# Expert layers of a hybrid encoder: a 128-row fold and transposes, rests of the hidden taken by TensorE, and side work set in every second chunk

## What was changed

Six things are done. (1) The fold multiplies 128 rows (the upper 64 of the second operand set to zero once) where it multiplied 64. (2) The light transposes turn all 128 rows. (3) The rest of the turned hidden is made in the accumulator: after the first half of gate and up, TensorE adds minus the identity times the head, and ScalarE copies what is left, which now releases down; VectorE no longer subtracts. (4) ScalarE splits unit 3c + 6 ahead of that copy. (5) The side work of the expert layer is given to other chunks, those whose down is heavy. (6) The turned selections have four buffers, and each accumulator bank is waited for by its own last use.

```diff
-TURN_SEL = {9: 0, 10: 1}
+SELECT = {2: 1, 10: 2}
+GATHER.update({13: [(2, 0), (2, 1)], 15: [(2, 2), (2, 3)], 17: [(2, 4), (2, 5)], 18: [(2, 6), (2, 7)]})
+TURN_SEL, WEIGH = {6: 0, 8: 1}, {9: 0}
 for _n in range(1, PAIRS):
+    _at = START[2 * _n]
+    TURN_SEL.update({_at - 2: 2 * _n, _at: 2 * _n + 1})
+    WEIGH[_at + 7] = _n
     if _n + 2 < len(SETS):
+        SELECT[_at + 8] = _n + 2
+        _at = END[2 * _n - 1] + 1
+        GATHER.update({_at: [(_n + 2, 0), (_n + 2, 1)], _at + 10: [(_n + 2, 6), (_n + 2, 7)]})
+        GATHER.update({_at + 2 * _k - 2: [(_n + 2, _k)] for _k in range(2, 6)})
-SCATTER = {END[_e] + 2 + _b: (_e, _b) for _e in range(EXPERTS - 2) for _b in range(BLOCKS)}
+SCATTER = {END[_e] + 2 + _e % 2 + 2 * _b: (_e, _b) for _e in range(EXPERTS - 2) for _b in range(BLOCKS)}
...
-        lower_half = order_tile("lower_half", [HALF_CAP, 2 * FC], F32R)
+        lower_half = order_tile("lower_half", [P, 2 * FC], F32R)
-        ident_r = sb("ident_r", [HALF_CAP, HALF_CAP], F32R)
+        ident_r = sb("ident_r", [P, HALF_CAP], F32R)
...
+            def hT_left_over(again, c):
+                g = CHUNK_MOE + again * MOE_CHUNKS + c
+                n = HALF_CAP if light(again, c) else CAP
+                dst = turned_light(g)[:, :, HALF_CAP:CAP] if light(again, c) else turned_rest(g)[:, :, 0:CAP]
+                act.wait_ge(hT_left, again * MOE_CHUNKS + c + 1)
+                act.activation(dst, ps[:, 1, :].rearrange("p (k s) -> p k s", k=2)[:, :, 0:n], ACT.Copy
+                               ).then_inc(hT_ready, 1)
...
                         hT_heads(g0 + c, 1, 1)
+                    if c < MOE_CHUNKS - 2:
+                        split(k0 + 3 * c + 6)
+                    hT_left_over(again, c)
...
                     if c < MOE_CHUNKS - 2:
-                        split(k0 + 3 * c + 6)
                         split(k0 + 3 * c + 7)
...
-            def hT_light_rests(g):
-                dve.wait_ge(hT_h, g + 1)
-                dve.tensor_tensor(turned_light(g)[:, :, HALF_CAP:CAP],
-                                  ps[:, 1, :].rearrange("p (k s) -> p k s", k=2)[:, :, 0:HALF_CAP],
-                                  turned_light(g)[:, :, 0:HALF_CAP].bitcast(F32), ALU.subtract).then_inc(hT_ready, 1)
...
+            def turn_hidden_heavy(g):
                 pe.wait_ge(hid_ready, gated_count(g))
                 for f in range(2):
+                    last = pe.matmul(ps[:, 1, f * SEQ:f * SEQ + P], hid[:, 0, f * P:(f + 1) * P], ident[:, :],
+                                     is_transpose=True, start=(f == 0), stop=False, skip_group_check=True)
                 last.then_inc(hT_ps, 1)
+            def subtract_heads(g, n):
+                pe.wait_ge(hT_h, g + 1)
+                pe.matmul(ps[:, 1, :].rearrange("p (k s) -> p k s", k=2)[:, :, 0:n], minus_ident[:, :],
+                          turned_head(g)[:, :, 0:n], start=False, stop=True, skip_group_check=True
+                          ).then_inc(hT_left, 1)
...
+                            if half == 0:
+                                subtract_heads(g0 + c, HALF_CAP if light(again, c) else CAP)
```

More of the change, by code:

```diff
@@ L78 @@
 END = [ORDER.index((_e, EXPERT_CHUNKS - 1)) for _e in range(EXPERTS)]
-TURN_SEL = {9: 0, 10: 1}
+SELECT = {2: 1, 10: 2}
+GATHER = {3: [(1, 0), (1, 1), (1, 2)], 4: [(1, 3), (1, 4), (1, 5)], 5: [(1, 6), (1, 7)]}
+GATHER.update({13: [(2, 0), (2, 1)], 15: [(2, 2), (2, 3)], 17: [(2, 4), (2, 5)], 18: [(2, 6), (2, 7)]})
+TURN_SEL, WEIGH = {6: 0, 8: 1}, {9: 0}
 for _n in range(1, PAIRS):
[L82 to L89, removed]
+    _at = START[2 * _n]
+    TURN_SEL.update({_at - 2: 2 * _n, _at: 2 * _n + 1})
+    WEIGH[_at + 7] = _n
     if _n + 2 < len(SETS):
-        SELECT[_at + 1] = _n + 2
-        for _k in range(0, KD, 2):
-            GATHER[_at + 2 + _k // 2] = [(_n + 2, _k), (_n + 2, _k + 1)]
+        SELECT[_at + 8] = _n + 2
+        _at = END[2 * _n - 1] + 1
+        GATHER.update({_at: [(_n + 2, 0), (_n + 2, 1)], _at + 10: [(_n + 2, 6), (_n + 2, 7)]})
+        GATHER.update({_at + 2 * _k - 2: [(_n + 2, _k)] for _k in range(2, 6)})
 TOKENS = {10: 0, 11: 1}
 BLOCKS = 2 * TT
-SCATTER = {END[_e] + 2 + _b: (_e, _b) for _e in range(EXPERTS - 2) for _b in range(BLOCKS)}
+SCATTER = {END[_e] + 2 + _e % 2 + 2 * _b: (_e, _b) for _e in range(EXPERTS - 2) for _b in range(BLOCKS)}
 CLOSE = {END[EXPERTS - 2] + 2 + _n: divmod(_n, 2) for _n in range(BLOCKS)}
@@ L271, in build @@
         head5 = sb("head5", [P, UNIT], F32R)
-        selT = sb("selT", [P, 2, SEQ], F32R)
+        selT = sb("selT", [P, 4, SEQ], F32R)
+        minus_ident = sb("minus_ident", [P, P], F32R)
         xg_sum = sb("xg_sum", [P, KD, 2 * CAP], at=xT_rest_at)
@@ L314, in build @@
         scattered, added, returned = sem("scattered"), sem("added"), sem("returned")
+        lower_cleared = sem("lower_cleared")
+        hT_left = sem("hT_left")
         ident_rounded, lower_taken, folded = sem("ident_rounded"), sem("lower_taken"), sem("folded")
@@ L343, in piece_bank, with block_bank @@
             return (6, 7, 4, 5)[k % 4] if s == 1 else 6 + k % 2
+        def block_bank(b):
+            return 7 - b % 2
+        last_use, prior = {}, {}
+        for c in range(MOE_CHUNKS):
+            uses = [(block_bank(SCATTER[c][1]), "block", SCATTER[c])] if c in SCATTER else []
+            uses += [(6, "turn", (TURN_SEL[c],))] if c in TURN_SEL else []
+            uses += [(7, "weigh", (WEIGH[c],))] if c in WEIGH else []
+            uses += [(piece_bank(*piece), "piece", piece) for piece in GATHER.get(c, ())]
+            for bank, kind, which in uses:
+                prior[kind, which] = last_use.get(bank)
+                last_use[bank] = kind, which
         def gathered(again, s, k):
@@ L683, in silu_light @@
                     act.wait_ge(count_taken, 1)
-                act.activation(lower_half[:, :], ps[HALF_CAP:P, 0, :], ACT.Copy).then_inc(lower_taken, 1)
+                act.activation(lower_half[HALF_CAP:P, :], ps[HALF_CAP:P, 0, :], ACT.Copy).then_inc(lower_taken, 1)
                 act.wait_ge(folded, light_count(c))
@@ L892, in take_selT @@
                 act.wait_ge(selT_ps, again * EXPERTS + e + 1)
-                act.activation(selT[:, e % 2, :], ps[:, 6, 0:SEQ], ACT.Copy).then_inc(selT_ready, 1)
+                act.activation(selT[:, e % 4, :], ps[:, 6, 0:SEQ], ACT.Copy).then_inc(selT_ready, 1)
             def experts(again):
@@ L996, in _ @@
             act.activation(esd[:, 0, 0:1], gap[:, 0, 1:2], ACT.Silu)
-            act.activation(ident_r[:, :], ident[0:HALF_CAP, 0:HALF_CAP], ACT.Copy).then_inc(ident_rounded, 1)
+            act.activation(ident_r[:, :], ident[:, HALF_CAP:P], ACT.Copy).then_inc(ident_rounded, 1)
+            act.activation(minus_ident[:, :], ident[:, :], ACT.Copy, scale=-1.0).then_inc(ident_rounded, 1)
             more = experts(0)
@@ L1514, in add_tokens @@
                 dve.wait_ge(scattered, again * ADDS + BLOCKS * e + b + 1)
-                dve.tensor_tensor(xa[:, i, cols], ps[:, 6 + b % 2, :], xa[:, i, cols], ALU.add).then_inc(added, 1)
+                dve.tensor_tensor(xa[:, i, cols], ps[:, block_bank(b), :], xa[:, i, cols], ALU.add).then_inc(added, 1)
             def take_back():
@@ L1548, in experts @@
                     counts()
+                    dve.memset(lower_half[0:HALF_CAP, :].bitcast(F32), 0.0).then_inc(lower_cleared, 1)
                     weights()
@@ L1555, in experts @@
                         split(k0 + 3 * c + 4)
[L1556 to L1559, removed]
                     if c - 1 in WEIGH:
@@ L1889, in fold @@
             def fold(c):
+                pe.wait_ge(lower_cleared, 1)
                 pe.wait_ge(lower_taken, light_count(c))
@@ L1893, in fold @@
                           skip_group_check=True).then_inc(folded, 1)
-            def turn_hidden_light(g):
+            def turn_hidden_heavy(g):
                 pe.wait_ge(hid_ready, gated_count(g))
                 for f in range(2):
-                    last = pe.transpose(ps[:, 1, f * SEQ:f * SEQ + HALF_CAP], hid[0:HALF_CAP, 0, f * P:(f + 1) * P],
-                                        ident[0:HALF_CAP, 0:HALF_CAP])
+                    last = pe.matmul(ps[:, 1, f * SEQ:f * SEQ + P], hid[:, 0, f * P:(f + 1) * P], ident[:, :],
+                                     is_transpose=True, start=(f == 0), stop=False, skip_group_check=True)
                 last.then_inc(hT_ps, 1)
+            def subtract_heads(g, n):
[3 more added lines that the diff above has]
+                          ).then_inc(hT_left, 1)
             def turn_hidden(g, banks, bank):
@@ L2038, in pieces_done, with bank_free @@
                     pe.wait_ge(xg_gained_act, gained_act_of(again, s, k))
+            def bank_free(again, kind, *which):
+                earlier = prior[kind, which]
+                if earlier is None:
+                    if again:
+                        pieces_done(again, 0)
+                    return
+                kind, which = earlier
```

(37 more changed lines are left out.)

## The program it belongs to

```python
def moe_swiglu(x, router_w, w_gate, w_up, w_down):
    logits = (xf @ router_w).astype(jnp.float32)
    top_vals, top_idx = lax.top_k(logits, TOP_K)
    top_w = jax.nn.softmax(top_vals, axis=-1)
    comb = jnp.sum(jax.nn.one_hot(top_idx, N_EXPERTS) * top_w[..., None], axis=1)
    for e in range(N_EXPERTS):
        ye = swiglu(xf, w_gate[e], w_up[e], w_down[e])   # (silu(x @ w_gate) * (x @ w_up)) @ w_down
        out = out + comb[:, e:e + 1] * ye
```

## Where the time went without the edit

| | |
|---|---|
| measured, median of 3 | 1319.97 us |
| profiled execution, its own time | 1320.72 us |
| its span | 1318.9 us |
| busy over the span: PE, DVE, ACT | 1272.7, 1137.3, 967.0 us |
| split of a unit: ACT head, DVE rest, mean (500 to 1240 us) | 1914, 2278 ns |
| issue to issue of 512-column matmuls in a run | 0.23 us |
| 256-column matmul (gathering), mean (500 to 1240 us) | 282 ns |
| 700 to 800 us: PE, DVE, ACT busy; DMA | 99.17, 94.86, 82.87 us; 392 GB/s |
| 600 to 700 us: PE, DVE, ACT busy; DMA | 100.00, 97.75, 83.11 us; 411 GB/s |
| from 500 to 1240 us: units fetched, rate, DMA busy | 281, 399 GB/s, 99.6% |

### Profiler output for the unedited kernel

How to read it: one execution, slowest core, us unless ns; L and a number is a source line. 1 busy time by engine, 2 the same in 40 slices (tenths; PEclk the granted TensorE clock), 3 DMA queues, 4 the chain that set the end, 5 groups by cost and what they waited for, 6 DMA issues and landing times.

```text
span 1318.9 us, 16197 instructions
## 1 busy us (share of the span) xinstructions
PE 1272.7 (96%) x6018; PEld 975.9 (74%) x6018; DVE 1137.3 (86%) x1038; ACT 967.0 (73%) x998; POOL 66.5 (5%) x49
## 2 busy tenths in 40 slices
PE   9998999999998999999999999999999999999995
PEld 7886888888966776777777777777777777777653
DVE  6676644468788999999999999999999999999997
ACT  5665433346767788888888888888888888888884
POOL 2000510005100010000000000000000000000000
PEclk8998999998999999999999999999999999999998
DMA  9733565554244899999999999999999999999992
GB/s 350 284 127 124 191 216 185 189 189 155 101 160 161 322 360 416 366 389 402 408 419 412 384 394 377 400 411 415 398 387 380 390 405 421 409 393 404 414 404 79
DMA packets 59765, 421.78 MB, mean 320 GB/s; under 512 B 6896, under 2 KB 7056, under 8 KB 9504
## 3 DMA queue, kind: packets, MB, share of 16 engines
q1 hardware_dynamic: 57440, 413.16, 79.8%
q0 software_dynamic: 1856, 7.37, 1.6%
q10 hardware_dynamic: 384, 0.13, 0.1%
HBM read 418.02 MB, written 2.62 MB: 319 GB/s over the span
## 4 chain that ended last, share of the span: by engine, by line
PE 80%; DVE 8%; ACT 6%; DMA 4%; issue 2%; POOL 0%; SPq 0%; POOLq 0%; ACTq 0%; DVEq 0%
PE ps L1646 18%; PE ps L1648 16%; PE ps L1647 16%; PE ps L1883 6%; PE ps L1885 6%; DVE rest L1024 4%; PE ps L1938 3%; ACT head L624 3%; PE ps L1940 3%; DMA stage<-units 2%; PE ps L1892 2%; PE ps L1908 1%; PE ps L1899 1%; DMA rel_bias_by_distance<-rb_rows 1%; DMA bias<-rel_bias_by_distance 1%
## 5 line engine op out<-in xcount | busy, mean ns | idle before, releaser
L1024 DVE TENSOR_TENSOR rest<-stage,head 128x2048 fp32r<-128x2048 f32 x391 | 898.3, 2323 | 27.6 <-ACT head L624 27.4
L624 ACT ACTIVATE head<-stage 128x2048 fp32r<-128x2048 f32 x391 | 740.5, 1912 | 47.0 <-PE ps L1648 30.6
L1646 PE MATMUL ps<-head,hT_head 128*128 128x512 f32 x312 | 127.6, 409 | 0.0
L1648 PE MATMUL ps<-head,hT_rest 128*128 128x512 f32 x312 | 121.9, 391 | 0.0
L1647 PE MATMUL ps<-rest,hT_head 128*128 128x512 f32 x312 | 121.8, 391 | 0.0
L1646 PE MATMUL ps<-head,xT_head 128*128 128x512 f32 x240 | 95.6, 398 | 1.6 <-DVE xT_rest L1211 1.0
L1647 PE MATMUL ps<-rest,xT_head 128*128 128x512 f32 x240 | 94.2, 393 | 0.0
L1648 PE MATMUL ps<-head,xT_rest 128*128 128x512 f32 x240 | 94.2, 392 | 0.0
L692 ACT ACTIVATE hT_head<-ps 128x256 fp32r<-128x256 f32 (+1 forms) x67 | 27.9, 416 | 90.1 <-PE ps L1908 88.8
L1646 PE MATMUL ps<-head,xg_odd 128*128 128x512 f32 x224 | 90.8, 405 | 0.0
L1883 PE MATMUL ps<-head,xg_odd 128*128 128x512 f32 x224 | 90.5, 404 | 0.0
(11 more groups left out here) (287 smaller groups left out, 2030.5 us busy)
## 6 DMA issues: line engine op xcount, KB each, us to landing
stage<-units SPq DMA_DIRECT2D x391, 1024.0 KB, 7.1
ln_rows<-ln_g POOLq DMA_DIRECT2D x4, 512.0 KB, 6.9
ln_rows<-ln_b POOLq DMA_DIRECT2D x4, 512.0 KB, 9.0
rel_bias_by_distance<-rb_rows POOLq DMA_DIRECT2D x1, 1536.0 KB, 12.1
xT_in<-x_channels SPq DMA_DIRECT2D x2, 512.0 KB, 7.1
xa<-x SPq DMA_DIRECT2D x1, 1024.0 KB, 22.1
bias<-rel_bias_by_distance POOLq DMA_DIRECT2D x1, 1024.0 KB, 11.5
out<-xa SPq DMA_DIRECT2D x4, 256.0 KB, 2.0
```

Source lines behind the costliest of these rows:

```text
L624: act.activation(head_of(k), stage[:, k % STAGE_SLOTS, :], ACT.Copy).then_inc(head_ready, 1)
L1024: dve.tensor_tensor(rest[:, k % STAGE_SLOTS, :], stage[:, k % STAGE_SLOTS, :], head_of(k).bitcast(F32), ALU.subtract).then_inc(rest_ready, 1)
L1646: pe.matmul(dst, lhs_head, rhs_head, start=start, stop=False, skip_group_check=True)
L1648: return pe.matmul(dst, lhs_rest, rhs_head, start=False, stop=stop, skip_group_check=True)
```

## Expected

TensorE was taken to set the expert layer's pace, VectorE and DMA close behind; gains of 0.35 and 0.25 less costs of 0.25 and 0.1 us per pair gave 14 us over 56 pairs: 1306 us, 1293 to 1322 in 8 of 10.

## Measured

Run time went up by 0.53%.

The changed kernel takes 1327.66 us (median of 9 runs, 1325.08 to 1331.03) against 1321.49 us before (9 runs): a ratio of 1.0053, 95% interval 1.0039 to 1.0066. It is slower, by about 6 us. The profiled execution has a span of 1328.3 us (1318.9 before).

A forecast was written before the change was run, and what follows sets the result against it.

The forecast's parts named there:

- ScalarE's two more copies: Expert layer, ScalarE ahead of the fold: some 0.65 us more work per pair, on 83% busy, priced at 0.1 us.
- VectorE is off the path: Expert layer: VectorE loses 0.69 us of work per pair, nearly all off the path, since TensorE hardly waits for it.
- The fold and the light transposes with 128 rows: Expert layer, TensorE: going from 64-row to 128-row instructions removes irregular starts and issue waits, gaining 0.35 us per pair.
- The new places of the side work: Expert layer: moving side work to other chunks removes half of the fold's waits for ScalarE, gaining 0.25 us per pair.
- The two subtractions: Expert layer, TensorE: two added subtractions, estimated at 0.12 us each, cost 0.25 us per pair.
- The sum: Whole expert layer: 0.35 + 0.25 - 0.25 - 0.1 = 0.25 us gained per pair, 14 us over 56 pairs.
- The way to the other side: Rival: ScalarE 0.4 us late for the fold in every pair, subtractions at full price, 1331 us; chance of slower 0.14.
- the 407 GB/s: Expert layer's DMA stream: the rate it must then deliver; 600 to 700 us already reached 411, so little gain lost.

## Afterwards

### Why the prediction was wrong

The forecast was 1306 us, a gain of 14 us; the kernel took 1327.66 us, 6 us more than before. **The main cause is the drain of a finished expert's output, which the change left behind a split and a copy in ScalarE's program.** The drain is ScalarE's copy of a finished expert's output out of the accumulator. With it moved back in front of them, and nothing else touched, the changed kernel takes 1308.07 us: the late drain costs 19.6 us. The kernel before, with the drain behind one split and nothing else changed, takes 1332.26 us instead of 1321.87 us.

How it acts: at each of seven experts' ends VectorE has to make the rest of the output from ScalarE's head of it, and behind that stand two splits and the product that makes the hidden. At the end of expert 2 the drain comes 3.68 us after the transposes instead of 0.76 us (at the others 2.8 to 3.7 us instead of 0.7 to 0.8). VectorE idles for it (16.4 us in 7 places), its 4.5 us of splits come as much later, and TensorE, out of work, waits for the hidden (the product that the transposes turn): 2.8 us at the ends of experts 0, 2 and 4, 1.8 us at that of expert 6, and 1.4 us at those of experts 1, 3 and 5. Behind each of the four long waits the clock was granted at half for 3.4 us; with the changed kernel's long waits filled with matmuls of no use it took 1323.43 us instead of 1327.66 us (6.0 us less in the profiled executions), so 4 to 6 us of the loss are the clock's. The Trainium skill ("PSUM — Partial Sum Buffer", section "Engine vs sequencer instructions") says that the queues of ScalarE and VectorE are strictly first in, first out; the trace agrees, since VectorE did not start the split behind the drain in the 2.56 us that it waited, though ScalarE had the head for it done at 810.45, before the wait began at 811.30.

Step by step:

- *ScalarE's two more copies, between splits, cost 0.1 us per pair of chunks, ahead of the fold; VectorE is off the path, since TensorE hardly waits for it.* The step that failed. The new order of ScalarE was priced at one reader, the fold, and the drain that stands in the same order seven times, and on which VectorE waits, was put at nothing; it cost 19.6 us. VectorE hardly stopped TensorE before, but at an expert's end that says nothing of slack: the hidden was done at 815.60 for transposes at 815.75, the shortest distance seen, and TensorE had already idled 0.07 us.
- *The fold and the light transposes with 128 rows give 0.35 us per pair, 20 us over 56 pairs.* Held nearly in full: alone they took the kernel from 1321.74 to 1304.95 us, 16.8 us.
- *The new places of the side work give 0.25 us per pair, 14 us, by half of the waits for the fold.* Right in kind, twice too large: added to the 128-row forms, together with the waits by bank, they gave 6.8 us. The waits were counted twice: 19.6 us are those of the weight load and 7.0 us those of the matmul of the same folds. All 56 intervals up to the fold took 25.9 us, and at the ordinary 0.23 us they would take 12.9 us, so 13.0 us were there to gain from, not 26.6.
- *The two subtractions cost 0.25 us per pair and ScalarE's copies 0.1 us, 20 us in all.* Over-priced: with the drain in time, the kernel with the subtraction on TensorE is 10.0 us slower than the one with it on VectorE. The 112 subtractions hold TensorE 0.09 us each, not 0.12. The 10.0 us are net of what VectorE's relief gave, which no run shows by itself.
- *The sum, 14 us to the good.* With the drain in time the measured gain is 13.8 us, but by luck: the two gains were put some 10 us too high in all and the cost of the subtraction 10 us too high. The term that was missing is the drain's 19.6 us.
- *The way to the other side: ScalarE late for the fold in every pair, 1331 us.* The time was near, by luck; the mechanism was not: the intervals up to the fold shrank from 25.9 to 24.1 us in sum. ScalarE was late, for another reader and in seven places.
- *DMA can deliver the 407 GB/s that are asked.* Held: the kernel at 1298.12 us drew 413 GB/s from 700 to 800 us. (A pair took 15.8 us, not 15.7, by its 281 units in 740 us, which asks for 405 GB/s; nothing hangs on it.)

So the change without the subtraction and its copy carried 24 us of gain (1298.12 us); the subtraction gave 10 us of it back, and the drain that its copy and the earlier split made late gave back another 20.

### What to carry to other kernels

When an instruction is put ahead in an engine's program, list everything that now stands behind it, the rare items too, and for each of them the engine that waits for it and its slack there; here a wait that stopped TensorE seven times for 1.4 to 2.8 us cost more than 112 subtractions. Totals of waits do not show where there is no slack left: read the timeline at the one chunk in sixteen that differs. A weight load and its matmul that wait for the same event are one wait, not two. Work taken off an engine that is not the bottleneck and put on the one that is costs what it takes there, here 10 us net.

### What the runs showed of the hardware

The 64-row instructions among 128-row ones cost more than their own time. From 64 to 128 rows, in the fold and the light transposes and with nothing else changed, the intervals behind the 56 folds fell from 21.0 to 13.7 us, behind the transposes from 23.5 to 17.1 us, and even in the down matmuls that follow from 227.9 to 222.6 us. The Trainium skill ("TensorEngine Tiling (Array Packing)", section "Key Properties") states that changing the tiling mode drains TensorE; 0.375 us behind a 64-row fold and 0.244 us behind a 128-row one agree with that if the 64 rows are a mode of their own, which no run here shows. The number of columns of the weights did not matter in that way: the fold kept its 64 columns, and in the down of light chunks matmuls with 64-column weights alternate with 128-column ones and start 0.23 us apart.

The clock can fall behind a single idle time of TensorE. In the changed kernel it was halved behind three out of three of 2.8 us, and behind the fourth of 1.85 us, where another of 1.70 us stood 3 us ahead of it. Shorter ones decided it either way: in the kernel before with the drain late, the four waits of 1.7 us at the ends of even experts brought one half-clock stretch, and the waits of 1.2 to 1.4 us at the other ends brought none in either kernel. An idle time of 1.9 us at about 495 us was followed by half the clock in that kernel and not in the kernel before (1.88 us) or in the changed one with the rests made on VectorE (1.92 us), so its length alone does not decide. The Trainium skill ("TensorE: Matmul & The Clock Gate", section "What's actually happening") says that a hardware monitor sets the clock by how busy the engine has recently been. The changed kernel with the long waits filled by matmuls of no use agrees: TensorE kept its clock in all four places.
